# A running scan for the pooled windows, history sums on VectorE, earlier loads for layer 2 and new places in a four-layer decoder trunk

### What is the reference?

```python
def multi_pool(xn, hist, start_pos, wp, bp, scale):        # odd layers
    z = jnp.concatenate([hist, xn], axis=1)                # hist: 15 rows (zeros for the prompt)
    cs = cumsum of z along positions, with a zero row ahead
    for g, w in enumerate((2, 4, 8, 16)):                  # 256 channels each
        wsum = cs[15+1 : 15+1+l] - cs[15+1-w : 15+1-w+l]   # trailing sum over w positions
        cnt = minimum(pos + 1, w)
        outs.append(wsum / cnt - xn)
    y = einsum('blgi,gij->blgj', p, wp) + bp
    return y * scale, z[:, -15:]

def reference(...):
    for layer in range(4):
        # even: rmsnorm, x @ w_in (1024 x 2048), chunked spatial gate and RG-LRU, @ w_out
        # odd:  rmsnorm, multi_pool
        xp = xp + mixer(rmsnorm(xp, norm_mix)); xs = the same for the sample tokens with their states
        x  = x + square(relu(rmsnorm(x, norm_ffn) @ w1)) @ w2      # 1024 -> 4096 -> 1024
    return rmsnorm(x, norm_final), and the new states
```

### What does the change do?

In odd layers a window sum is one scan (`state + x[n] - x[n-w]`) for windows 4, 8 and 16, with the last column carried to the next tile by a GpSimd copy into WCAR; window 2 keeps its one add. A history column more (16 in place of 15) stands ahead of each row. The sample history is loaded in another layout and summed by four VectorE reductions a layer, then transposed by TensorE. Layer 2's loads and masks stand earlier in the order, its state transposes at other places, and the tables of places have new numbers.

```diff
 PACE = {
-    (5, 0): [0, 1.1, 2.0, 3.85, 5.25, 5.8, 6.85, 7.85, 8.8],
-    (5, 1): [5.1, 6.2, 7.65, 9.15, 10.25, 11.2, 12.25, 13.25, 14.2],
+    (5, 0): [0, 0.504, 1.589, 3.85, 6.427, 6.447, 7.156, 7.85, 8.8],
+    (5, 1): [5.1, 6.2, 7.495, 8.995, 10.095, 11.2, 12.25, 13.25, 15.45],
...
 MLPN = {
-    0: [11.6, 12.1, 14.15, 13.05],
+    0: [11.6, 12.1, 14.15, 12.456],
...
-        SPT = [XNTR[:, 2048 * h:2048 * (h + 1)].bitcast(F32) for h in range(2)]
+        SPT = XNTR[:, 0:3840].bitcast(F32).rearrange("p (j d) -> p j d", j=15)
+        SPS = XNTR[:, 3840:4096].bitcast(F32)
...
         def state_place(l, at, k):
-            return (at + 1 if l else 3) + 0.2 * k
+            return at + (1.5, 1.9, 3.0, 3.3)[k] if l else 3 + 0.2 * k
...
             def odd_sample(l, b):
                 yield place(l, 4, 4.3)
                 ps = bank("sel", l, vSmp, (l, "sel", 0))
-                pe.wait_ge(dSpt, (l, 1))
-                for c in range(8):
-                    for h in range(2):
-                        mm = handle.matmul(ps[:, c * 16 + h * 8:c * 16 + (h + 1) * 8],
-                                           SPT[h][0:120, c * 128:(c + 1) * 128], SEL[0:120, c // 2, :], start=True,
-                                           stop=True)
-                mm.then_inc(*mSel.up(l))
+                for g in range(4):
+                    pe.wait_ge(vHist, (l, g))
+                handle.transpose(ps[:, 0:128], SPS, IDENT[:]).then_inc(*mSel.up(l))
...
-                    cur, off = xn, 0
-                    for step in range(g + 1):
-                        yield at + 0.05 + 0.04 * step
-                        sh = 1 << step
-                        nxt = SW[(c % 2) * 2 + step % 2]
...
-                        tt(nxt[:, off + sh:527], cur[:, off + sh:527], cur[:, off:527 - sh], ALU.add).then_inc(
-                            *vWin.up((l, t, c, step)))
-                        cur, off = nxt, off + sh
+                    yield at + 0.05
+                    cur = SW[c % 4]
...
+                    if g:
+                        if t:
+                            dve.wait_ge(kWin, (l, t - 1, c))
+                        else:
+                            dve.wait_ge(kZero, (l, "w"))
+                        handle.tensor_tensor_scan(cur[:, 0:512], xn[:, 16:528], xn[:, 16 - w:528 - w], WCAR[:, c:c + 1],
+                                                  ALU.add, ALU.subtract).then_inc(*vWin.up((l, t, c, "s")))
+                    else:
+                        tt(cur[:, 0:512], xn[:, 16:528], xn[:, 15:527], ALU.add).then_inc(*vWin.up((l, t, c, "s")))
...
+            def odd_history(l):
+
+                for g in range(4):
+                    j0 = 16 - (2 << g)
+                    yield 16 * (2 * l) + 11.0 + 0.3 * g
+                    dve.wait_ge(dSpt, (l, 7))
+                    handle.tensor_reduce(SPS[32 * g:32 * (g + 1), :],
+                                         SPT[32 * g:32 * (g + 1), j0:15, :].rearrange("p j d -> p d j"),
+                                         mybir.AxisListType.X, ALU.add).then_inc(*vHist.up((l, g)))
...
             def prepare(l, at):                       # GpSimd: gate weights, mask
                 e_ = l // 2
-                yield at - 0.2
+                yield at - (2.2 if l else 0.2)
...
-                yield at - 0.1
+                yield at - (2.1 if l else 0.1)
...
+                    if c >= 2 and t < 3:              # GpSimd, after each scan
+                        yield at + 0.27
+                        pool.wait_ge(vWin, (l, t, c, "s"))
+                        handle.tensor_copy(WCAR[:, c:c + 1], SW[c % 4][:, 511:512]).then_inc(*kWin.up((l, t, c)))
...
             def prepare(l, at):                       # SyncE: spatial gate weights, states
                 e_ = l // 2
-                yield at - 0.3 if l else -11.9
+                yield at - 3.3 if l else -11.9
...
-                    yield at + 1.1 + 0.2 * k
+                    if k == 1:
+                        yield at + 1.6
...
             def pool_state(l, b):
                 yield b + 0.2
                 sp.wait_ge(mG, (l - 1, 3, 3))
-                for h in range(2):
-                    handle.dma_start(out=SPT[h][0:120, :], in_=I["st_pool"][l // 2, h * 8:(h + 1) * 8].rearrange(
-                        "b j d -> (b j) d")).then_inc(*dSpt.up((l, h)))
+                for c in range(8):
+                    j0 = 16 - (2 << (c // 2))
+                    handle.dma_start(out=SPT[16 * c:16 * (c + 1), j0:15, :],
+                                     in_=I["st_pool"][l // 2, :, j0:15, c * 128:(c + 1) * 128]).then_inc(
+                        *dSpt.up((l, c)))
```

More of the change, by code:

```diff
@@ L43 @@
 PACE = {
[12 rows of a table removed]
[12 rows of a table added]
 }
 MLPN = {
-    0: [11.6, 12.1, 14.15, 13.05],
[L60 to L64, removed]
+    0: [11.6, 12.1, 14.15, 12.456],
+    1: [12.6, 13.1, 14.6, 14.588],
+    2: [13.468, 14.416, 15.244, 15.016],
+    3: [13.1, 13.9, 13.751, 14.5],
+    4: [12.788, 13.581, 14.288, 14.246],
+    5: [11.014, 13.05, 14.05, 13.95],
 }
 FINP = {
-    0: [0.3, 0.1, 2.35, 0.55],
-    1: [7.0, 0.1, 8.5, 0.45],
+    0: [0.3, 0.1, 2.681, 0.553],
+    1: [7.298, 0.1, 8.5, 0.45],
     2: [14.13, 0.11, 15.15, 0.07],
-    3: [15.07, 0.11, 15.72, 0.1],
-    4: [15.1, 0.01, 16.3, 0.1],
+    3: [15.07, 0.11, 15.72, 0.108],
+    4: [15.1, 0.01, 16.173, 0.144],
 }
@@ L164, in build @@
         INVCNT = sb("INVCNT", [128, 16], F32)
-        SEL = sb("SEL", [128, 4, 8], F32)
         WMT = sb("WMT", [128, 8, 128], BF16)
@@ L172, in build @@
         XCAR = sb("XCAR", [128, 4, 3], F32)
-        PCAR = sb("PCAR", [128, 8, 15], F32)
+        PCAR = sb("PCAR", [128, 8, 16], F32)
+        WCAR = sb("WCAR", [128, 8], F32)
         HIST = sb("HIST", [128, 12, 16], F32)
@@ L883, in pe_program @@
                     else:
-                        parts.append(out_T([PCAR[:, c, :] for c in range(8)], 15, ("pool_p", l), 16 * s + 11.0,
+                        parts.append(out_T([PCAR[:, c, 1:16] for c in range(8)], 15, ("pool_p", l), 16 * s + 11.0,
                                            lambda c, l=l: [(kPcar, (l, 3, c))]))
@@ L1535, in odd @@
                     gain = MIX0 + l * 8 + c
-                    stt(xn[:, 15:527], X[:, c, c0:c0 + N], VECT[:, gain:gain + 1], RS[:, :], op0=ALU.mult,
+                    stt(xn[:, 16:528], X[:, c, c0:c0 + N], VECT[:, gain:gain + 1], RS[:, :], op0=ALU.mult,
                         op1=ALU.mult).then_inc(*vXn.up(("mix", l, t, c)))
@@ L1539, in odd @@
                     dve.wait_ge(kPin, (l, t, c))
-                    cur, off = xn, 0
-                    for step in range(g + 1):
-                        yield at + 0.05 + 0.04 * step
-                        sh = 1 << step
-                        nxt = SW[(c % 2) * 2 + step % 2]
[L1545 to L1550, removed]
-                        tt(nxt[:, off + sh:527], cur[:, off + sh:527], cur[:, off:527 - sh], ALU.add).then_inc(
-                            *vWin.up((l, t, c, step)))
-                        cur, off = nxt, off + sh
+                    yield at + 0.05
+                    cur = SW[c % 4]
+                    if c >= 4:
+                        dve.wait_ge(vWin, (l, t, c - 4, "p"))
+                        if c >= 6 and t < 3:
+                            dve.wait_ge(kWin, (l, t, c - 4))
+                    elif t % 2 == 1:
+                        dve.wait_ge(vWin, (l, t - 1, 4 + c, "p"))
+                        dve.wait_ge(kWin, (l, t - 1, 4 + c))
+                    elif t == 2:
+                        dve.wait_ge(kWin, (l, 1, 4 + c))
+                    if g:
[7 more added lines that the diff above has]
+                        tt(cur[:, 0:512], xn[:, 16:528], xn[:, 15:527], ALU.add).then_inc(*vWin.up((l, t, c, "s")))
                     yield at + 0.25
-                    dve.wait_ge(vWin, (l, t, c, g))
+                    dve.wait_ge(vWin, (l, t, c, "s"))
                     if t:
@@ L1559, in odd @@
                         dve.wait_ge(mO, (l - 1, 3, 7))
-                    stt(CAT[:, c, :], cur[:, 15:527], 1.0 / w, xn[:, 15:527], op0=ALU.mult,
+                    stt(CAT[:, c, :], cur[:, 0:512], 1.0 / w, xn[:, 16:528], op0=ALU.mult,
                         op1=ALU.subtract).then_inc(*vWin.up((l, t, c, "p" if t else "q")))
@@ L1564, in odd @@
                             dve.wait_ge(vWin, (l, t, c - 1, "p"))
-                        tt(TMP15[:, 0:w - 1], cur[:, 15:15 + w - 1], INVCNT[:, 0:w - 1], ALU.mult).then_inc(
+                        tt(TMP15[:, 0:w - 1], cur[:, 0:w - 1], INVCNT[:, 0:w - 1], ALU.mult).then_inc(
                             *vWin.up((l, t, c, "f")))
                         dve.wait_ge(vWin, (l, t, c, "f"))
-                        tt(CAT[:, c, 0:w - 1], TMP15[:, 0:w - 1], xn[:, 15:15 + w - 1], ALU.subtract).then_inc(
+                        tt(CAT[:, c, 0:w - 1], TMP15[:, 0:w - 1], xn[:, 16:16 + w - 1], ALU.subtract).then_inc(
```

(16 more changed lines are left out.)

### What does the profiler show before the change?

The page is one execution under the profiler, slowest core; times in us unless marked ns, Lnnn a source line. Parts: engine busy times, 40 slices in busy tenths (PEclk is TensorE's granted clock), DMA queues, the critical chain, the costliest instruction groups (busy, mean ns, idle before and its releaser), DMA issues.

```text
span 2424.4 us, 41143 instructions; the slowest of 8 cores (2418.1 to 2424.4 us)
## 1 busy us (share of the span) xinstructions
PE 2323.7 (96%) x13410; PEld 1258.4 (52%) x13410; DVE 1314.9 (54%) x2068; ACT 885.0 (37%) x1613; POOL 753.2 (31%) x977
## 2 busy tenths in 40 slices
PE   5788999999999998999999999999999999999998
PEld 3333444456665444455565444445666544456665
DVE  3665555447755764455553554355675576552324
ACT  3654535333223231345254343453332323232223
POOL 3233223134432331233233322322444233232321
PEclk8899999999999998999999999999999999999999
DMA  9354667685555553565666466567444444445551
GB/s 208 70 75 62 96 84 99 84 127 70 70 73 71 72 75 50 77 91 77 96 96 101 74 97 94 76 99 113 73 70 70 70 70 70 72 70 92 88 100 72
DMA packets 196592, 205.97 MB, mean 85 GB/s; under 512 B 7624, under 2 KB 186992, under 8 KB 196356
## 3 DMA queue, kind: packets, MB, share of 16 engines
q0 software_dynamic: 181056, 179.58, 52.0%
q1 hardware_dynamic: 15044, 23.68, 3.4%
q10 hardware_dynamic: 288, 0.09, 0.0%
HBM read 373.97 MB, written 10.89 MB: 159 GB/s over the span
## 4 chain that ended last, share of the span: by engine, by line
PE 85%; DVE 4%; issue 4%; ACT 3%; DMA 2%; POOL 1%; ACTq 0%; DVEq 0%; SPq 0%; POOLq 0%
PE ps L825 67%; PE ps L740 4%; PE ps L663 2%; PE ps L640 2%; PE ps L688 2%; PE ps L721 2%; DVE XN L1317 1%; PE ps L763 1%; PE ps L594 1%; DVE TR L1551 1%; DVE X L1624 1%; DMA ring<-w_in 1%; PE ps L857 1%; DMA TR<-x_s 1%; PE ps L705 0%
## 5 line engine op out<-in xcount | busy, mean ns | idle before, releaser
L825 PE MATMUL ps<-HT,ring 128*128 128x512 bf16 (+3 forms) x5120 | 933.9, 340 | 6.5 <-DVE X L1624 4.2
L825 PE MATMUL ps<-XN,ring 128*128 128x512 bf16 (+2 forms) x5088 | 923.3, 339 | 4.1 <-ACT RT L1154 3.7
L825 PEld LDWEIGHTS ps<-HT,ring 128*128 128x128 bf16 x5120 | 494.4, 98 | 409.6 <-issue 25.8
L825 PEld LDWEIGHTS ps<-XN,ring 128*128 128x128 bf16 x5088 | 496.6, 98 | 402.1 <-issue 13.3
L1859 POOL TENSOR_TENSOR HT<-RT 128x512 bf16<-128x512 f32 (+2 forms) x480 | 454.2, 952 | 378.0 <-ACT RT L1154 375.0
L1154 ACT ACTIVATE RT<-ps 128x347 f32<-128x347 f32 (+2 forms) x640 | 324.7, 513 | 593.5 <-PE ps L825 577.8
L1624 DVE TENSOR_TENSOR X<-X,ps 128x512 f32<-128x512 f32 (+3 forms) x640 | 367.0, 582 | 242.4 <-PE ps L825 235.4
L1750 POOL DMA_DIRECT2D ring<-ffn_w x128 | 116.4, 909 | 633.0 <-PE ps L825 515.4
L1631 DVE TENSOR_TENSOR HT<-RT 128x512 bf16<-128x512 f32 (+2 forms) x160 | 101.7, 635 | 300.7 <-ACT RT L1154 299.9
L950 ACT ACTIVATE SQF<-X 128x512 f32<-128x512 f32 x224 | 134.2, 624 | 149.7 <-DVE SQP L1299 142.0
L1551 DVE TENSOR_TENSOR TR<-TR 128x526 f32<-128x526 f32 (+3 forms) x160 | 136.8, 855 | 19.1 <-POOL TR L1843 7.7
(11 more groups left out here) (248 smaller groups left out, 1648.5 us busy)
## 6 DMA issues: line engine op xcount, KB each, us to landing
ring<-ffn_w POOLq DMA_DIRECT2D x128, 1024.0 KB, 10.5
ring<-w_in POOLq DMA_DIRECT2D x28, 1024.0 KB, 10.4
ring<-w_out POOLq DMA_DIRECT2D x14, 1024.0 KB, 10.2
X<-x_p SPq DMA_DIRECT2D x8, 1024.0 KB, 14.1
y_p<-XBUF SPq DMA_DIRECT2D x24, 256.0 KB, 3.2
y_p<-RT SPq DMA_DIRECT2D x8, 256.0 KB, 2.6
XNT<-st_pool SPq DMA_DIRECT2D x4, 480.0 KB, 10.1
pool_s<-st_pool SPq DMA_DIRECT2D x2, 896.0 KB, 18.1
```

Source lines behind the costliest of these rows:

```text
L825: mm = handle.matmul(PS[b][:, 0:N], W[:, k, mi * 128:(mi + 1) * 128], rhs, start=(k == 0), stop=(k == 7))
```

### What were the times without the change?

| what | value |
|---|---|
| median of the runs | 2425.3 us (lowest 2424.48) |
| the profiled execution's own time | 2425.95 us |
| its span (slowest core) | 2424.4 us |
| spans of the 8 cores | 2418.1 to 2424.4 us |
| mean granted TensorE clock of the slowest core | 0.984 |
| PE busy | 2323.7 us (96%) |
| DVE busy | 1314.9 us (54%) |
| ACT busy | 885.0 us (37%) |
| POOL busy | 753.2 us (31%) |
| chain that ended last | PE 85%, DVE 4%, issue 4%, ACT 3%, DMA 2% |
| TENSOR_TENSOR_SCAN of 128x512 f32 in even layers, mean | 1369 ns |

### What was predicted before the run?

TensorE, busy 96% of the span, was taken to bound the kernel. Matmuls 7.7, clock 5, loads 8.3, scan 1.5 and places 1 summed to 23.5 us off, so 2402 us, with 2388 to 2416 us for 8 times in 10.

### Faster or slower?

New time over old: 0.9835, so faster.

The kernel after took 2387.65 us, the median of 6 runs, against 2428.73 us for the kernel before in 6 runs; the ratio is 0.9835, with an interval of 0.982 to 0.985.

What follows compares the result with a forecast made beforehand.

Steps and rivals of the forecast that it cites:

- What bounds the kernel: Where the change acts: TensorE, busy 96% of the span, so time comes off only where it loses work, waits or low clock.
- The tiny matmuls: Sample history, layers 1 and 3: one transpose replaces 32 matmuls, minus 7.7 us; clock not falling behind, about minus 5 us.
- The early loads: Layer 2's state load, started earlier: TensorE's wait goes, minus 5.8 us, and the slow clock behind it, about minus 2.5.
- The scan: VectorE's window sums: 160 adds become 16 adds and 48 scans, 137 to about 75 us; gives 1 to 2 us.
- The history sums: Eight sums of the sample history on VectorE: they add back perhaps 8 us of VectorE work.
- The places: New order of pieces: may trim a few of TensorE's small waits and bring others; counted as minus 1 us.
- The way to a slower time: GpSimd's carry copies wait for scans, delaying squares and weight loads; new order adds layer-boundary waits: 2435 us; over 2% slower 0.02.

Runs made afterwards that it cites:

- run 32: Not a label of a run: the words belong to "TensorE had run 32 tiny matmuls in a row", said of the kernel before; no separate kernel or time.

### Why was the prediction right in direction and short in size?

The main cause of the gain is twofold, and the halves are of like size. One half was at the ends of the mixers of layers 1 and 3, where TensorE had run 32 tiny matmuls in a row and, in layer 1, had waited for layer 2's states: of the 42.0 us between the two traces, those two stretches have 20.8 us, as the mean of the cores. (A stretch lies between the same two of ScalarE's relu instructions on MLP results in both kernels, so that it holds the same MLP work.) The other half is in the main the new order of pieces, which brought 12 to 19 us: with the old tables alone put back the kernel took 2406.1 us, 18.5 us more than 2387.65, and the kernel before with the new tables alone took 2411.95 us, against 2427.15 us (ratio 0.9949, 12 us).

- **What bounds the kernel** was said to be TensorE, 96% busy and 85% of the chain. Right: 59 us less work on VectorE was worth about 3 us, while 6.7 us less on TensorE came back in full.
- **The tiny matmuls** were put at 7.7 us of their own and 5 us of clock. With them alone put back the kernel took 2399.53 us, 11.9 us more; by the stretches they cost 10.2 us. Where the clock stayed full a block took 3.47 us against 0.11 us for the transpose, 6.7 us in the two layers; the clock cost 3.3 us. So the kind of cost was right and both sizes were too large, the clock's most: over the 8 cores and two layers the clock fell at 10 of the 16 blocks and stayed full at six. That it can fall without any wait is shown: TensorE was busy 10.00 of 10 us and the granted clock was 0.68.
- **The early loads** were put at 8.3 us, a wait of 5.8 and a slow restart of 2.5. With the loads late the kernel took 2399.31 us, 11.7 us more; in the stretch concerned it was 9.1 us, 6.4 of waits and 2.7 of clock. Right in mechanism and nearly in size; a wait of 1.44 us for the mask was not in the sum. The tiny matmuls and the loads together were forecast at 21.0 us, and the two ends of odd mixers gave 20.8. That is in part luck: undone one by one the parts gave 10.2 and 9.1 us, against 12.7 and 8.3 forecast.
- **The scan** was put at 1.5 us, since TensorE waits for pooled rows only about 2 us. With the adds back it was 2.9 us in the odd mixers' stretches (ratio to the kernel before 0.9859, against 0.9835), two waits of some 1.2 us. A small miss. The history sums took 12.0 us of VectorE in place of about 8; without them the mixers of layers 1 and 3 were 0.3 and 0.6 us shorter, on every core.
- **The places** were put at 1 us. This is the step that failed, and it alone makes the forecast fall short, by 17.5 us going by the kernel with the old tables put back. It was reasoned that TensorE's small waits are few and that new places remove some and bring others. The list of waits did not show what they cost: the old tables have 8.9 us more waits, and besides them 10.2 us more busy time for the same matmuls. A wait of 2.11 us in layer 0 was followed by 25 matmuls in 8.22 us (329 ns each) with layer 0's old places, and by 19 in 4.26 us (224 ns each) with the new ones. By the stretches some 6 us of the effect lie in layer 0, 6 us in layer 2 and 6 us in the mixers of layers 1 and 3; the part in layer 0 is the least sure, and with its old places alone put back the ratio to the kernel before was 0.9865, against 0.9835.
- **The way to a slower time**, carry copies on GpSimd that hold back its other work, did not come about: GpSimd did wait 21.9 us for the scans, 2.8 us at the longest, but TensorE's waits for GpSimd's squares stayed at 8.1 us, the 36 copies have a median of 188 ns, and GpSimd is busy 752.0 us against 753.2 before.

The Trainium skill, "TensorE: Matmul & The Clock Gate", section "What's actually happening", has the array's clock gated by how busy the array has been, in windows that run on by themselves whatever the kernel does. The trace agrees in so far as one and the same wait of 2.11 us was followed by the low clock in one order and by the full clock in another, and by both on different cores of one run (0.50 on four, 1.00 on two with the old tables). That where the wait fell in such a window is the reason no run here shows. What stays open is which of the new numbers does it: the tables were tried whole and for layer 0, not row by row.

### What carries over to other kernels?

Line up the traces of two kernels by an operation that comes in the same order in both, and subtract stretch by stretch: effects of 1.5 us in 2400 become sharp where the cores agree, and parts that were undone one by one (10.2, 9.1, 2.9 and 19.1 us) can be added up against the whole of 42.0. Look at every core too, since the same block or wait was followed by the low clock on some and not on others. When the engine that bounds is 96% busy, don't price a new order of work by the listed waits alone: here the old order cost 8.9 us in waits and 10.2 us more in busy time for the same matmuls. Take from the bounding engine even little work such as 32 matmuls of 8 columns, which cost 10.2 us in two blocks, and give it to one that has room, though it be clumsy there: eight reductions took 12.0 us of VectorE and cost the kernel about 0.9 us.

### What did the runs show of the hardware that was not expected?

- The granted clock can fall while TensorE has no idle time at all, as it did at 10 of 16 blocks of tiny matmuls with these put back. Beside the run with the small matmuls put back, the kernel before shows it in its own busy times by stretch (columns as above):

```profile
2080.00:2090.00 10.00, 10.00 (x54) 6.75 (x53) 2.71 (x8) 0.00 (x0) 0.00 (x0) 0.78 0.32 53
2090.00:2100.00 10.00, 10.00 (x60) 4.86 (x59) 5.14 (x8) 3.41 (x6) 0.87 (x1) 0.88 0.27 35
2100.00:2110.00 10.00, 10.00 (x52) 4.89 (x51) 5.41 (x10) 1.91 (x3) 0.00 (x0) 1.00 0.49 84
```

- The same wait, two clocks. Behind the 2.11 us wait in layer 0 the granted clock was 0.50, that is 1.2 GHz, on all 8 cores of the kernel before, and 1.00, 2.4 GHz, on 7 of 8 in the kernel after. Core 3 of each:

```profile
294.40:300.00 5.60, 5.59 (x14) 2.04 (x15) 1.99 (x3) 5.39 (x9) 1.43 (x1) 0.50 0.99 145
```

```profile
295.70:302.00 6.30, 6.28 (x30) 2.94 (x31) 1.99 (x3) 6.09 (x9) 1.41 (x1) 1.00 1.06 165
```

- A scan of 128x512 f32 takes nearly twice as long as an add of that size: 1284 ns against 692 ns, both in the median. The Trainium skill, "DVE: opcode table, instruction layouts, handler registers and perf-mode slots", section "6. Datapath and trigger behaviour", says that the built-in scan runs at half throughput, and the trace agrees. So against two adds of window 4 (706 ns each in the median of the kernel before) it saves 0.1 us, and most of what it saves comes from the three and four adds of windows 8 and 16.
- A reduction of 32x1920 f32, read with a stride of 128 elements, took 3448 ns, the longest of the eight, and one of 32x128 took 267 ns: 1.8 ns for each further element.
- GpSimd's copy into PCAR has two durations. Before, the 64 copies of 128x15 f32 took 195 ns at the least and 737 ns in the median; after, the 64 of 128x16 took 191 and 197 ns. So the extra column is not what makes them short, as the least times are alike. With the adds and the 15 columns put back the median was 742 ns. Which of VectorE's work makes the copy long was not tried by itself. The groups of before, of after and with the adds back (the mean is over both durations):

```profile
L1847 POOL COPY PCAR<-TR 128x15 f32<-128x15 f32 x64 | 33.1, 517 | 178.2 <-DVE TR L1536 176.3 <-POOL TR L1843 0.4
```

```profile
L1853 POOL COPY PCAR<-TR 128x16 f32<-128x16 f32 x64 | 20.1, 314 | 145.5 <-DVE TR L1533 143.2
```

```profile
L1843 POOL COPY PCAR<-TR 128x15 f32<-128x15 f32 x64 | 38.2, 597 | 168.7 <-DVE TR L1532 167.1
```
